# The first loads and norms in another order, and the result stored by column halves

**Trace summary.** One profiled execution on the slowest core, in us unless ns is written; L12 is line 12 of the kernel. 1 busy time (PEld: TensorE's weight loads), 2 busy tenths in 40 slices (PEclk: granted clock), 3 DMA queues, 4 the chain that ended last, 5 costly groups with the idle time before them and its releaser, 6 DMA issues.

```text
span 3757.3 us, 44601 instructions
## 1 busy us (share of the span) xinstructions
PE 3615.0 (96%) x18532; PEld 3032.7 (81%) x18532; DVE 1652.1 (44%) x2745; ACT 1406.3 (37%) x2460; POOL 281.2 (7%) x262
## 2 busy tenths in 40 slices
PE   7999998999999999999999999888999998899999
PEld 6888877888888888877688888777888877688887
DVE  3332456553324332654843324675433246653332
ACT  3322464342224322535633224355422244543221
POOL 0000003300000000003500000130000002200000
PEclk9999999999999999999999999989999999899999
DMA  4333311023333332332133332210233322003332
GB/s 136 97 96 95 92 54 49 12 91 96 100 96 96 97 100 90 90 87 61 34 95 97 100 96 80 58 46 1 90 99 98 96 70 64 23 23 101 96 98 87
DMA packets 235976, 299.27 MB, mean 80 GB/s; under 512 B 10240, under 2 KB 180352, under 8 KB 235776
## 3 DMA queue, kind: packets, MB, share of 16 engines
q1 hardware_dynamic: 235632, 295.71, 26.1%
q10 hardware_dynamic: 144, 0.72, 0.1%
HBM read 294.29 MB, written 2.10 MB: 79 GB/s over the span
## 4 chain that ended last, share of the span: by engine, by line
PE 83%; DVE 9%; ACT 6%; issue 1%; POOL 0%; DMA 0%; SPq 0%; DVEq 0%; ACTq 0%
PE ps L334 13%; PE ps L336 13%; PE ps L335 13%; PE ps L373 7%; PE ps L375 7%; PE ps L374 7%; PE ps L603 3%; PE ps L605 3%; PE ps L604 3%; PE ps L920 2%; PE ps L1195 2%; PE ps L885 2%; PE ps L667 1%; PE ps L668 1%; PE ps L669 1%
## 5 line engine op out<-in xcount | busy, mean ns | idle before, releaser
L334 PE MATMUL ps<-r_X,r_WS 128*128 128x512 f32 x2208 | 863.3, 391 | 5.3 <-DVE f_AR L821 2.3
L279 DVE TENSOR_TENSOR r_WS<-f_W,r_WS 128x1024 fp32r<-128x1024 f32 (+2 forms) x561 | 655.1, 1206 | 474.6 <-ACT r_WS L270 474.4
L336 PE MATMUL ps<-r_X,r_WS 128*128 128x512 f32 x2208 | 859.6, 389 | 0.0
L335 PE MATMUL ps<-r_X,r_WS 128*128 128x512 f32 x2208 | 859.2, 389 | 0.0
L270 ACT CAST r_WS<-f_W 128x1024 fp32r<-128x1024 f32 (+2 forms) x561 | 549.9, 1026 | 386.5 <-DMA f_W<-in_ffn_w_down 204.1
L334 PEld LDWEIGHTS ps<-r_X,r_WS 128*128 128x128 f32 x2208 | 414.6, 188 | 90.5 <-DVE f_AR L821 3.1
L336 PEld LDWEIGHTS ps<-r_X,r_WS 128*128 128x128 f32 x2208 | 414.5, 188 | 86.7
L335 PEld LDWEIGHTS ps<-r_X,r_WS 128*128 128x128 f32 x2208 | 414.7, 188 | 85.1
L748 DVE TENSOR_TENSOR f_AR<-ps,f_AR 128x512 f32<-128x512 f32 x132 | 91.3, 691 | 801.2 <-PE ps L336 760.0
L735 ACT CAST r_AR<-f_AR 128x512 fp32r<-128x512 f32 x132 | 81.9, 621 | 801.6 <-DVE f_AR L748 801.6
L373 PE MATMUL ps<-r_WS,r_AR 128*128 128x512 f32 x688 | 268.6, 390 | 1.3 <-DVE r_AR L1483 1.3
(11 more groups left out here) (377 smaller groups left out, 4941.5 us busy)
## 6 DMA issues: line engine op xcount, KB each, us to landing
f_W<-in_ffn_w_gate SPq DMA_DIRECT2D x88, 512.0 KB, 3.7
f_W<-in_ffn_w_up SPq DMA_DIRECT2D x88, 512.0 KB, 3.7
f_W<-in_ffn_w_down SPq DMA_DIRECT2D x88, 512.0 KB, 3.7
f_W<-in_w_gate_up SPq DMA_DIRECT2D x88, 512.0 KB, 3.5
f_W<-in_w_down SPq DMA_DIRECT2D x44, 512.0 KB, 3.8
f_W<-in_odd_w_in SPq DMA_DIRECT2D x40, 512.0 KB, 3.7
f_W<-in_even_w_in SPq DMA_DIRECT2D x24, 512.0 KB, 3.7
f_W<-in_w_in SPq DMA_DIRECT2D x20, 512.0 KB, 3.7
```

The costliest lines, as they stand in the source:

```text
L279: q.e.tensor_tensor(l, M.raw_of(t), h.bitcast(F32), ALU.subtract).then_inc(*q.up("w_lo", t))
L334: q.e.matmul(bank, wh[:, k - k0, js], x[0][:, k, :], start=(k == 0), stop=False)
L335: q.e.matmul(bank, wh[:, k - k0, js], x[1][:, k, :], start=False, stop=False)
L336: mm = q.e.matmul(bank, wl[:, k - k0, js], x[0][:, k, :], start=False, stop=(k == nk - 1))
```

**Old kernel.**

| what | value |
| --- | --- |
| time, median of 3 | 3754.64 us |
| profiled execution, its own time | 3759.11 us |
| profiled execution, span | 3757.3 us |
| TensorE matmul busy | 3615.0 us (96%) |
| VectorE busy | 1652.1 us (44%) |
| ScalarE busy | 1406.3 us (37%) |
| chain that ended last, by engine | PE 83%, DVE 9%, ACT 6% |
| mean granted TensorE clock | 0.983 |
| last addition on VectorE, start and length | 3753.54 us, 0.69 us |

**Computes.**

```python
def rmsnorm(x, w):
    y = x * lax.rsqrt(jnp.mean(x * x, axis=-1, keepdims=True) + NORM_EPS)
    return y * w

def swiglu(x, w_gate, w_up, w_down):          # 1024 -> 2816 -> 1024
    return (jax.nn.silu(x @ w_gate) * (x @ w_up)) @ w_down

h = x                                         # 512 x 1024
for layer in range(2):
    f = swiglu(rmsnorm(h, nw[0]), ...)
    h = h + 0.5 * rmsnorm(f, nw[1])
    u = rmsnorm(h, nw[2])
    h = h + rmsnorm(mixer(u, ...), nw[3])
    f = swiglu(rmsnorm(h, nw[4]), ...)
    h = h + 0.5 * rmsnorm(f, nw[5])
...                                           # two more blocks, each:
    h = h + mixture(rms_norm(h, g1), ...)
    h = h + swiglu(rms_norm(h, g2), ...)
return h
```

**Patch.** The one load of all tokens becomes four, one for each block, each with a semaphore of its own (`in_x0` to `in_x3`). The constants are laid out anew, so that the identity matrix and the epsilon column come first; these 130 columns are loaded first, and the other 998 columns and the per-row weights are loaded after the first six weight tiles, with a semaphore `in_r`. Blocks 2 and 3 of the tokens are loaded ahead of weight tiles 2 and 3. The engines wait for `in_k` (first constants and per-column weights), for the token block that they read, and for `in_r` only where it is first used. ScalarE makes one small square root before the first norm. In join -1 the splits of the first weight tiles move behind the norms of blocks 0 and 1. The result is stored in eight pieces of 128 x 512, the left column halves first.

```diff
-K_ID, K_TRI, K_ONE, K_LOW, K_CAUS, K_R64, K_R32, K_SEL, K_EPS, K_N = (0, 128, 256, 384, 512, 1024, 1088, 1120, 1126, 1128)
+K_ID, K_EPS, K_TRI, K_ONE, K_LOW, K_CAUS, K_R64, K_R32, K_SEL, K_N = (0, 128, 130, 258, 386, 514, 1026, 1090, 1122, 1128)
...
@@ next_act @@
     if n < 0:
-        q.wait_ge("in")
+        q.wait_ge(f"in_x{m}")
...
@@ join_act (join_dve likewise, with split_lo) @@
         norm_act(q, M, n, m)
         if m == 2:
             turned_act(q, M, n, 0)
-        split_hi(q, M, t + 1 + m if m != 2 else t + 2)
+        if n >= 0 or m >= 2:
+            split_hi(q, M, t + 1 + m if m != 2 else t + 2)
         next_act(q, M, n, m)
-        split_hi(q, M, t + 1 + m)
+        if n >= 0 or m:
+            split_hi(q, M, t + 1 + m if n >= 0 or m > 1 else t + 1)
+    if n < 0:
+        q.wait_ge("in_r", "rowp")
     if n < 9:
         q.e.activation(M.wm, M.rp(0, 1), ACT.Silu)
     turned_act(q, M, n, 1)
...
 def pe(q, M):
-    q.wait_ge("in")
+    q.wait_ge("in_k", "colp")
     turned_pe(q, M, -1, 0)
     for n, st in enumerate(M.kinds):
+        if n == 1:
+            q.wait_ge("in_r", "rowp")
...
 def act(q, M):
-    q.wait_ge("in")
+    q.wait_ge("in_k", "colp")
+    q.e.activation(M.wm, M.IDN[:, 0:1], ACT.Sqrt)
     join_act(q, M, -1)
...
 def dve(q, M):
-    q.wait_ge("in")
+    q.wait_ge("in_k", "colp")
     join_dve(q, M, -1)
+    q.wait_ge("in_r", "rowp")
...
 def pool(q, M):
-    q.wait_ge("in")
+    q.wait_ge("in_r", "rowp")
...
 def sp(q, M):
-    e.dma_start(M.H, a["x"].rearrange("b (m p) d -> p (b m) d", p=P)).then_inc(*q.up("in", "x", by=16))
-    e.dma_start(M.KCt[:, :], a["consts"]).then_inc(*q.up("in", "consts", by=16))
-    e.dma_start(M.CPt[:, 0:C_N], a["colp"]).then_inc(*q.up("in", "colp", by=16))
-    e.dma_start(M.RPt[:, 0:R_N], a["rowp"].partition_broadcast(P)).then_inc(*q.up("in", by=16))
+    def tokens(m):
+        e.dma_start(M.H[:, m, :], a["x"][0, m * P:(m + 1) * P, :]).then_inc(*q.up(f"in_x{m}", by=16))
+    e.dma_start(M.KCt[:, 0:K_TRI], a["consts"][:, 0:K_TRI]).then_inc(*q.up("in_k", "consts", by=16))
+    tokens(0)
+    e.dma_start(M.CPt[:, 0:C_N], a["colp"]).then_inc(*q.up("in_k", "colp", by=16))
+    tokens(1)
...
     for t, (src, nk, width) in enumerate(M.tiles):
...
+        if t in (2, 3):
+            tokens(t)
+        elif t == SLOTS:
+            e.dma_start(M.KCt[:, K_TRI:K_N], a["consts"][:, K_TRI:K_N]).then_inc(*q.up("in_r", "consts", by=16))
+            e.dma_start(M.RPt[:, 0:R_N], a["rowp"].partition_broadcast(P)).then_inc(*q.up("in_r", "rowp", by=16))
         if t >= SLOTS:
             q.wait_ge("w_used", t - SLOTS)
...
-    for m in range(4):
-        q.wait_ge("j_h0", 9, m)
-        q.wait_ge("j_h1", 9, m)
-        e.dma_start(M.out[0, m * P:(m + 1) * P, :], M.H[:, m, :]).then_inc(*q.up("out", m, by=16))
-    q.wait_ge("out", 3)
+    for h in range(2):
+        for m in range(4):
+            q.wait_ge(f"j_h{h}", 9, m)
+            e.dma_start(M.out[0, m * P:(m + 1) * P, h * 512:(h + 1) * 512],
+                        M.H[:, m, h * 512:(h + 1) * 512]).then_inc(*q.up("out", h, m, by=16))
+    q.wait_ge("out", 1, 3)
```

More of the change, by code:

```diff
@@ L578, in join_dve @@
             turned_dve(q, M, n, 0)
-        split_lo(q, M, t + 1 + m if m != 2 else t + 2)
+        if n >= 0 or m >= 2:
+            split_lo(q, M, t + 1 + m if m != 2 else t + 2)
         next_dve(q, M, n, m)
-        split_lo(q, M, t + 1 + m)
+        if n >= 0 or m:
+            split_lo(q, M, t + 1 + m if n >= 0 or m > 1 else t + 1)
     turned_dve(q, M, n, 1)
```

**Estimate beforehand.** TensorE, busy 96% of the span and without a gap after its first product, bounds the kernel. First product 11.0 us earlier and 0.5 us at the end: 3754.6 - 11.5 = 3743.1 us, range 3738 to 3748.5 us.

**Outcome.** Change in run time: -0.33%.

The changed kernel takes 3744.06 us (median of 7, 3741.87 to 3745.81). Seven executions of the kernel before, taken with them, had a median of 3756.76 us (3754.3 to 3759.27). The ratio is 0.9967 with a 95% interval of 0.9957 to 0.9977: 12.7 us by the medians, 9 to 16 us by the interval.

The account below looks back on a forecast made before the run.

Parts of the forecast that it names:

- first product: TensorE's first real product, after the serial chain of loads, table load, norms and split: at 14.9 us, 11.0 us earlier.
- all engines wait for the first weight tile: Start of the kernel before: all engines wait until some 3.8 MB have landed, the first weight tile at 13.9 us.
- landing of the first 0.71 MB: Before the first norm only first constants, block 0 and per-column weights must land: about 5.2 us.
- table load in the chain: Between the first landing and the first product, one table load stays in the chain: 1.28 us.
- norms of two blocks: In the chain before the first product: two norms of some 2.4 us each.
- split of the first weights and turned tokens: The first weights' split, now between the norm and the turned tokens, before the first product: about 3.4 us.
- The weights stayed ahead: Weight loads: the tiles come in at the same rate and stay ahead of TensorE by a microsecond or more.
- the way to no gain: Per-row weights land near 21 us; at half load rate they delay the second half to about 35 us: 3754 us.
- Half as large a last store: End of the kernel: the last store, half as large, after the last addition, saves 0.5 us.

**Why the prediction was right, and where its steps were off.**

The prediction was 3743 us, 11.5 us less than before, with a range from 3738 to 3748.5 us. The changed kernel takes 3744.06 us, 12.7 us less than the seven executions of the kernel before beside it. That the time came within 1.1 us of the forecast is in part luck: the gain was 1.2 us larger than forecast, and the kernel before, taken at 3754.64 us from three executions, had a median of 3756.76 us in seven, 2.1 us more, so that the two partly cancel. The main cause of the gain is the one forecast: the first real product of TensorE starts 12.03 us earlier (13.86 us instead of 25.89 us), and TensorE, which bounds the kernel and is busy for 96% of the span, hardly waits behind it, so that the lead is carried to the end. The changed kernel with its old stores, in which only the way in is new, took 3744.62 us, the same ratio of 0.9967 to the kernel before.

**What shortened the chain.** Three things stood in a row before the first product: a wait for loads, two table loads, and the weights' split ahead of the norms. (The prediction had all engines wait for the first weight tile as well. They waited for the four first loads alone, to about 12.1 us; only ScalarE's cast waited for the tile, and the rest of the chain for the cast.) With one small square root ahead of everything, and nothing else changed, the first product started at 22.93 us. With that and the norms moved ahead of the splits it started at 20.22 us; with that and the new order of loads, at 18.21 us. With all of them it started at 13.86 us. The last step is larger than the two parts together (9.1 us below 22.93 us, where the parts give 2.7 and 4.7 us), because each part alone runs into the other's wait: with the norms ahead, the one semaphore still holds everything until 12.15 us, when the per-row weights have landed; with the new loads, ScalarE still stands before the cast of the first weight tile until 8.89 us. Only together does the chain begin at 5.8 us.

**The terms of the forecast chain**, which add up to 14.7 us, though the prediction put them at 14.9 us:

| term | forecast | measured |
| --- | --- | --- |
| landing of the first 0.71 MB | 5.2 us | 5.79 us |
| table load in the chain | 1.28 us | none; 0.23 us for the small square root |
| norms of two blocks | 4.8 us | 4.71 us (6.02 to 10.73 us) |
| split of the first weights and turned tokens | 3.4 us | 3.13 us (10.73 to 13.86 us) |
| first product | 14.9 us | 13.86 us |

The table load was the step that failed: 1.28 us were put into the chain for it, and it took nothing there. A second miss went the other way, as the loads landed 0.6 us later than forecast; so the first product came only 1.0 us earlier than forecast. The prediction took the table load for a part of the chain, as it had been before. But here its cost depended on what stood in front of it in ScalarE's program. In the kernel before, the first instruction of ScalarE, a cast, has two semaphores to wait for, the one of the four first loads and the one of its weight tile. Its trace shows a wait of its own (13.95 us, 0.02 us) ahead of the table load, and the load behind it, begun only when the weight tile had landed. After the change, the first instruction is the small square root, which has one semaphore to wait for; no wait for data stands ahead of its table load. ScalarE's instructions before (first block) and after (second block):

```profile
14.00 1.28 ACT L270 ACT_TABLE_LOAD   x1 [14.00 <-DMA f_W<-in_ffn_w_gate]
15.29 1.04 ACT L270 CAST r_WS<-f_W 128x1024 fp32r<-128x1024 f32 x1
```

```profile
0.74 1.28 ACT L2848 ACT_TABLE_LOAD   x1 [0.74 <-PEq L3015]
5.82 0.20 ACT L2848 ACTIVATE f_SM<-f_KC 128x1 f32<-128x1 f32 x1 [3.79 <-DMA f_CP<-in_colp]
```

That the second semaphore is what put the wait ahead of the load is read from these traces; no run gave the small square root two semaphores to wait for. So the load moved from 14.00 us to 0.74 us, into time in which ScalarE had nothing to do. Since the same table also serves the casts and squares, the second load that stood between the square and the square root of the first norm is gone as well. With the small square root as the only change, the way from the landing of the first weight tile to the first product fell from 11.96 to 9.34 us, by 2.62 us for two loads of 1.28 us. The Trainium skill, "ScalarE: Activation LUTs", section "What ACT_TABLE_LOAD costs", gives about 1283 ns for the load and about 1380 ns more for a drain, 2.66 us in all for every switch to a different set of tables. The load's own 1.28 us agree with this trace; the drain does not show in it: two loads less gave 2.62 us, not 5.3 us, and in the kernel before the square root began at 18.70 us, right behind the load that ended at 18.69 us.

**Half a microsecond that is not the change's.** In the two profiles the lead of 12.03 us at the first product is 11.51 us when the transpositions for the second half of the tokens start (36.76 us before, 25.25 us after). In between TensorE runs without a gap both times, but its products of 256 columns follow each other by 0.21 us at first and by 0.12 us later. The first pace fits the lower of its two clock levels, 1.2 and 2.4 GHz (256 columns in 0.21 us); the granted clock in the profile's windows reads 1.00 in both parts, so only the products themselves show it. The faster pace began 5.0 us after the first product before the change, and 6.1 us after it with the change, which makes the 0.5 us. But this differs from execution to execution. In the changed kernel with its old stores, whose way in is the same, it began after 3.3 us, and the stretch from the first product to those transpositions took 10.1 us instead of 11.4 us. In a second profile of the kernel before, with no change, it began after 3.7 us, and the stretch took 10.3 us instead of 10.9 us.

**The weights stayed ahead, and the late loads were in time.** The prediction named as the way to no gain that the per-row weights, moved behind 6.4 MB of other loads, would land late and hold up the second half. They landed at 12.73 + 9.3 = 22.0 us, 1.0 us later than its estimate of 21 us. The weight tiles were in time too: the first landed at 2.59 + 6.7 = 9.3 us and its cast began at 10.64 us, and ScalarE waited for none of them in the first 28 us. It read the per-row weights at 23.56 us with no idle time in front, and then waited 2.77 us for TensorE (start, length, engine, line, operation; in brackets the idle time before it and what ended it):

```profile
22.26 1.28 ACT L570 ACT_TABLE_LOAD   x1
23.56 0.20 ACT L570 ACTIVATE f_SM<-f_RP 128x1 f32<-128x1 f32 x1
26.54 0.84 ACT L536 ACTIVATE r_X<-ps,f_CP 128x256 fp32r<-128x256 f32 x2 [2.77 <-PE ps L526]
```

**The end.** Half as large a last store was put at 0.5 us. From the last addition to the end of the span it is 2.41 us instead of 3.07 us, and the last store lands 2.0 us after its issue instead of 2.6 us: 0.6 to 0.7 us. With the old stores put back, the median was 0.56 us higher and the ratio to the kernel before the same, so the timer can't separate it.

**The sum, and what stays open.** 12.03 us at the first product, with 0.6 us at the end, gives 12.6 us; measured were 12.7 us, with an interval of 9 to 16 us, so the times bear the sum out to within some 3 us and no closer. The profiled spans differ by 15.0 us, 2.8 us of it between the first 60 us and the last addition. That is not the change's: the kernel before, profiled a second time without any change, had its first product at 25.75 us and a span of 3745.5 us instead of 3757.3 us, with a granted clock of 0.95 instead of 0.91 between 2300 and 2600 us. The times bear the gain nevertheless: the executions of the kernel before, in three sets of 7, 18 and 9, lie between 3747.21 and 3759.67 us, and the seven of the changed kernel between 3741.87 and 3745.81 us. What stays open is how the gain of the single parts shows in the time: the kernel with the new loads alone (first product 7.7 us earlier) took 3751.8 us, and the one with the norms ahead alone (5.7 us earlier) took 3749.78 us, where the kernel before took 3757.75 us. The intervals of the two ratios are nearly the same and hold both leads, and only the traces separate the two kernels.

**What to carry to other kernels.**

Where one engine is busy from its first real instruction to the end, the wait before that instruction is part of the time, here nearly one to one (12.0 us at the first product, 12.7 us in the time): list what stands before it in a row, give each load the semaphore of its own reader, and order both the loads and the program of the helping engines by what that first instruction needs; the parts pay off together, since each alone runs into the next wait. A table load cost nothing here where it stood ahead of an instruction whose only wait was for data still coming in (it ran at 0.74 us), and its full 1.28 us where a wait for data stood ahead of it (it ran at 14.00 us) or where it came between two instructions of the chain (at 17.41 us). For an effect of a third of a per cent, compare times of many executions and stretches of the trace that lie ahead of the noise, not two spans.

**What the runs showed of the hardware.**

- The granted clock of the same program wanders from execution to execution in the stages where TensorE waits often: 0.91 and 0.95 in the same stretch of 300 us, and spans of 3757.3 and 3745.5 us for the same code.
- After the first product TensorE's products of 256 columns followed each other by 0.21 us for a time and by 0.12 us after that, with no gap in its work. The slower part lasted 3.3 us in one execution and 6.1 us in another with the same way in, and the granted clock of the profile's windows read 1.00 throughout.
- A table load of 1.28 us ran while the first loads were under way when no wait for data stood ahead of it (0.74 us), and only after the weight tile had landed when one did (14.00 us); in the second case the cast behind it began 0.01 us after its end.
